# Transposing the activations of tiles 5 to 11 by DMA instead of on TensorE, in a gated Fourier and spatial-gating encoder layer

**Profile.** One profiled execution on the slowest core, in us unless ns is written; L12 is line 12 of the kernel. 1 busy time (PEld: TensorE's weight loads), 2 busy tenths in 40 slices (PEclk: granted clock), 3 DMA queues, 4 the chain that ended last, 5 costly groups with the idle time before them and its releaser, 6 DMA issues.

```text
span 1270.5 us, 19981 instructions; the slowest of 8 cores (1264.0 to 1270.5 us)
## 1 busy us (share of the span) xinstructions
PE 1222.7 (96%) x6504; PEld 587.9 (46%) x6504; DVE 627.7 (49%) x945; ACT 483.2 (38%) x818; POOL 349.5 (28%) x430
## 2 busy tenths in 40 slices
PE   6798999999999999989999999999999999999997
PEld 1354454444444455545444444444444444444443
DVE  0383265364756578844435434443446444344434
ACT  1483312323423368743332333243323423333322
POOL 0221132730522332203713213213128122132121
PEclk9899999999999999999999999999999999999999
DMA  8999895234426297656312212121262112121111
GB/s 273 265 254 186 167 170 164 67 116 147 156 80 208 77 302 266 194 164 137 100 50 67 84 50 84 67 90 60 84 136 86 72 62 95 50 84 67 64 70 67
DMA packets 57331, 158.21 MB, mean 125 GB/s; under 512 B 6026, under 2 KB 18698, under 8 KB 56078
## 3 DMA queue, kind: packets, MB, share of 16 engines
q1 hardware_dynamic: 46814, 130.58, 31.2%
q0 software_dynamic: 9120, 17.96, 9.2%
q10 hardware_dynamic: 1296, 8.40, 1.9%
HBM read 143.41 MB, written 31.47 MB: 138 GB/s over the span
## 4 chain that ended last, share of the span: by engine, by line
PE 84%; DMA 8%; DVE 2%; POOL 2%; issue 2%; ACT 1%; ACTq 0%; SPq 0%; DVEq 0%; POOLq 0%
PE ps L680 42%; PE ps L607 13%; PE ps L490 6%; PE ps L778 6%; PE ps L772 6%; PE ps L690 5%; PE ps L447 3%; DMA arena<-w_ada 2%; DMA arena<-Gd 2%; DMA arena<-w_out 2%; DMA arena<-xA 1%; POOL arena L783 1%; POOL arena L675 1%; DMA Gd<-arena 1%; PE ps L500 1%
## 5 line engine op out<-in xcount | busy, mean ns | idle before, releaser
L680 PE MATMUL ps<-arena 128*128 128x512 bf16 x2688 | 602.6, 380 | 2.4 <-DVE arena L729 1.7
L680 PEld LDWEIGHTS ps<-arena 128*128 128x128 bf16 x2688 | 262.1, 98 | 318.3 <-issue 8.0
L764 ACT ACTIVATE arena<-ps 128x512 bf16<-128x512 f32 x192 | 113.2, 596 | 282.8 <-PE ps L680 257.6
L783 POOL TENSOR_TENSOR arena<-arena 128x512 bf16<-128x512 bf16 x84 | 116.3, 1384 | 248.5 <-DVE arena L781 248.5
L775 DVE TENSOR_TENSOR arena<-ps,arena 128x512 bf16<-128x512 f32 x96 | 66.3, 691 | 223.1 <-PE ps L772 223.1
L607 PE MATMUL ps<-arena 128*128 128x512 bf16 x768 | 171.3, 379 | 4.0 <-DVE arena L783 1.5
L408 POOL TENSOR_TENSOR stat<-stat,eps_sb 128x1 f32<-128x1 f32 (+1 forms) x114 | 29.2, 256 | 380.9 <-ACT arena L615 298.6
L612 DVE TENSOR_TENSOR arena<-ps,arena 128x512 f32<-128x512 f32 x96 | 66.0, 691 | 126.8 <-PE ps L607 126.8
L607 PEld LDWEIGHTS ps<-arena 128*128 128x128 bf16 x768 | 74.6, 98 | 93.2 <-issue 5.5
L427 DVE TENSOR_SCALAR arena<-arena,stat 128x1024 bf16<-128x1024 f32 x96 | 81.6, 876 | 60.1 <-POOL stat L410 59.8
L421 ACT ACTIVATE arena<-arena 128x1024 bf16<-128x1024 f32 x96 | 101.2, 1054 | 22.9 <-DMA arena<-xA 16.9
(11 more groups left out here) (80 smaller groups left out, 936.9 us busy)
## 6 DMA issues: line engine op xcount, KB each, us to landing
arena<-xB SPq DMA_DIRECT2D x96, 512.0 KB, 4.4
arena<-xA SPq DMA_DIRECT2D x48, 512.0 KB, 6.3
yu<-arena SPq DMA_DIRECT2D x48, 512.0 KB, 2.8
arena<-w_ada SPq DMA_DIRECT2D x24, 512.0 KB, 5.6
arena<-w_in POOLq DMA_DIRECT2D x9, 1024.0 KB, 17.9
arena<-w_ada ACTq DMA_DIRECT2D x8, 1024.0 KB, 23.7
Gd<-arena SPq DMA_DIRECT2D x48, 128.0 KB, 5.0
arena<-Gd SPq DMA_DIRECT2D x12, 512.0 KB, 8.1
```

The costliest lines, as they stand in the source:

```text
L680: S.pe([lambda e, kc=kc: e.matmul(ps[b][:], lhsT=w_in_sb[:, sec, kc, col:col + 128], rhs=tb.hT[:, kc, :], start=(kc == 0), stop=(kc == 7)) ...
L764: S.op("act", lambda e, b=b, so=so: e.activation(out=bv(so, 512), in_=ps[b][:], func=AF.Sigmoid), reads=[("ps", b)], writes=gk(so, 1024))
L783: S.op("pool" if dmc < 7 else "dve", lambda e: e.tensor_tensor(out=tb.mg[:, dmc, :], in0=tb.mg[:, dmc, :], in1=bv(sl[1], 512), op=ALU.add) ...
```

**Timings so far.**

- median of 3 runs: 1279.31 us (1278.76 to 1287.62)
- profiled execution: time, span of its slowest core: 1272.01 us, 1270.5 us
- spans of the eight cores: 1264.0 to 1270.5 us
- TensorE busy in matmuls: 1222.7 us (96% of the span)
- VectorE, ScalarE, GpSimd busy: 627.7, 483.2, 349.5 us
- granted TensorE clock, mean of a core: 0.992 to 0.995
- DMA: 158.21 MB, mean 125 GB/s; a load of `xB` (512 KB) lands in 4.4 us
- share of the chain that ended last, PE: 84%

**Computes.**

```python
h = rmsnorm(x, norm_g) * (1.0 + scale[:, None, :]) + shift[:, None, :]
z = h @ w_in                                            # (B, S, 4608)
a, ga, u, v, gb, ma, mb = jnp.split(z, IN_SPLITS, axis=-1)
y_a = fourier_branch(a, w_fmix, b_fmix) * jax.nn.silu(ga)
y_b = sgu_branch(u, v, sgu_ln_g, sgu_ln_b, w_s, b_s) * jax.nn.silu(gb)
merged = jax.nn.sigmoid(ma) * (y_a @ w_pa) + jax.nn.sigmoid(mb) * (y_b @ w_pb)
out = merged @ w_out
return x + gate[:, None, :] * out
```

**Patch.** From tile 4 on, each chunk of the next tile is transposed by one DMA from the staging buffer into hT as soon as it has been scaled; hT alternates between two buffers (the second is section A of w_in, which is not read any more then). Before the output matmuls VectorE applies scale and shift in place, in eight operations of 128x512. The staging buffer uses two slots of its four, and the gate row that had lain in section A moves to the other two. In these tiles, the first output group of eight matmuls is issued as seven, which wait for merged blocks 0 to 6, and one, which waits for block 7 too; this holds for tile 11 as well.

```diff
-    def x_sq(k, j):
+    def x_sq(k, j, jr=None):
+
+        jr = j if jr is None else jr
         si = stat2(1)
-        sq_op(k, si, xsr[:, j, :], gk(O_XSR + 2048 * j, 2048))
+        sq_op(k, si, xsr[:, jr, :], gk(O_XSR + 2048 * jr, 2048))
         rstd(1, stat[:, 0, si:si + 1], stat[:, 1, si:si + 1], [("st", si)], [("st1", si)])
-        return lambda: scale_op(k, j, si, O_XSR)
+        return lambda: scale_op(k, jr, si, O_XSR)
+
+    def dma_t(j, jr, off):
+
+        S.dma("sp", [lambda e: e.dma_start_transpose(out=hview(off)[:, :, j * 128:(j + 1) * 128], in_=xsr[:, jr, :])],
+              "s_tr%d" % j, reads=gk(O_XSR + 2048 * jr, 2048), writes=[("hraw", off, j)] + (gk(off, 8192) if j == 0 else []))
+
+    def modulate(off, slot):
+        hT = hview(off)
+        for kc in range(8):
+            S.op("dve", lambda e, kc=kc: e.tensor_scalar(
+                out=hT[:, kc, :], in0=hT[:, kc, :], scalar1=Gtab[:, kc, slot:slot + 1], scalar2=modT[:, kc, slot:slot + 1],
+                op0=ALU.mult, op1=ALU.add),
+                reads=[("hraw", off, j) for j in range(4)] + ["Gtab", "modT"], writes=gk(off + 1024 * kc, 1024))
...
-    def out_chunk(tb, T, j, k):
+    def out_chunk(tb, T, j, k, split=False):
...
-            S.pe([lambda e, b=b, dmc=dmc, half=half: e.matmul(
+            mm = [lambda e, b=b, dmc=dmc, half=half: e.matmul(
                 ps[b][:], lhsT=tb.mg[:, dmc, j * 128:(j + 1) * 128], rhs=w_out_sb[:, dmc, half * 512:(half + 1) * 512],
-                start=(dmc == 0), stop=(dmc == 7)) for dmc in range(8)],
-                reads=gk(tb.m, 8192) + woutk, writes=[("ps", b)])
+                start=(dmc == 0), stop=(dmc == 7)) for dmc in range(8)]
+            cut = 7 if split and half == 0 else 0
+            if cut:
+                S.pe(mm[:cut], reads=gk(tb.m, 1024 * cut) + woutk, writes=[("ps", b)])
+            S.pe(mm[cut:], reads=gk(tb.m, 8192) + woutk, writes=[("ps", b)])
...
+    O_GATE = O_XSR + 4096
...
-        ntb = TB()
+        ntb = TB(h=O_WIN) if T >= 4 and T % 2 == 0 else TB()
+        byd = T >= 4
...
                 if dmc in (1, 2, 4, 5):
                     j = (0, 0, 1, 1, 2, 3)[dmc]
                     sc.pop(0)()
+                    if byd:
+                        dma_t(j, j % 2, ntb.h)
                     if j + 2 < 4:
                         x_load(j % 2, rowsB(nxt, j + 2))
                     else:
                         out_load(T, j, OS[j])
                 if dmc in (0, 1, 3, 4):
                     j = (0, 1, 1, 2, 3)[dmc]
-                    sc.append(x_sq(j % 2, j))
+                    sc.append(x_sq(j % 2, j, j % 2 if byd else None))
...
-            fe2(ntb.h, nxt // 4)
-            out_chunk(tb, T, 0, OS[0])
+            if byd:
+                modulate(ntb.h, nxt // 4)
+            else:
+                fe2(ntb.h, nxt // 4)
+            out_chunk(tb, T, 0, OS[0], split=byd)
```

More of the change, by code:

```diff
@@ L287, in build_nc @@
                 + ["s_w%d" % k for k in range(9)] + ["s_gw%d" % k for k in range(16)]
-                + ["s_g2_%d" % k for k in range(NG2)])
+                + ["s_g2_%d" % k for k in range(NG2)] + ["s_tr%d" % k for k in range(4)])
     sems = {n: es.enter_context(nc.semaphore(n)) for n in semnames}
@@ L663, in gate_store @@
               "s_gr", reads=gk(XS[k], 4096), writes=[("gate_d", u)])
+    O_GATE = O_XSR + 4096
     def gate_fetch(u):
-        S.dma("sp", [lambda e: e.dma_start(out=fv(O_WIN, 1024), in_=dram_ap(gate_d, u * D, [[0, 128], [1, D]]))],
-              "s_gb", reads=[("gate_d", u)], writes=gk(O_WIN, 4096))
+        S.dma("sp", [lambda e: e.dma_start(out=fv(O_GATE, 1024), in_=dram_ap(gate_d, u * D, [[0, 128], [1, D]]))],
+              "s_gb", reads=[("gate_d", u)], writes=gk(O_GATE, 4096))
     def w_out_load():
@@ L1061, in build_nc @@
                 for k in ((0, 1) if dmc == 0 else (dmc + 1,)):
-                    gate_mul(O_WIN, k)
+                    gate_mul(O_GATE, k)
             merge(tb, dmc)
@@ L1100, in build_nc @@
             for j in range(4):
-                out_chunk(tb, T, j, OS[j])
+                out_chunk(tb, T, j, OS[j], split=(j == 0))
                 if j:
```

**Estimate beforehand.** TensorE was taken as the bound from tile 4 on. Five tile ends at about 1.0 us each, about 1 us at the last tile and none at tiles 4 and 8 summed to 5 to 7 us: 1274 us, range 1268 to 1300.

**Outcome.** Change in run time: -0.59%.

| | before | after |
|---|---|---|
| median, 11 runs each, same chip | 1281.53 us | 1274.35 us |
| ratio of after to before, 95% interval | | 0.9941 (0.9923 to 0.9960) |
| profiled execution: time, span of its slowest core | 1272.01, 1270.5 us | 1273.23, 1271.7 us |
| TensorE busy in matmuls | 1222.7 us | 1222.0 us |
| ScalarE busy | 483.2 us | 464.8 us |

A forecast was written before the change was run, and what follows sets the result against it.

The forecast's parts named there:

- a sum of 5 to 7 us: Total gain forecast from the tile ends from tile 4 on, including the last tile.
- The transposes hid a wait, and the cut lets TensorE start 0.8 us after the merges: At tile ends, 1.78 us of transposes covered waits for blocks 6 and 7; seven matmuls last until block 7 is there.
- About 1.0 us at each of five tile ends, 1 us at the last tile: Gain of about 1.0 us each at five tile ends, and about 1 us by the cut at the last tile.
- No gain at tiles 4 and 8: At these tile ends the output group already waited 1.37 us for GpSimd's late block 6, which the cut doesn't avoid.
- Nothing worse than no gain at tile 8: At tile 8's end the forecast had no gain, after a 1.37 us wait for block 6, and named no loss.
- A transpose lands in 4 to 7 us: Landing time assumed for a 256 KB DMA transpose, which no row priced; a plain 512 KB load lands in 4.4 us.
- the slack of 7.8 us for the squares: Chunk 3's squares on ScalarE need chunk 1's transpose, two staging slots being used; 7.8 us lie between issue and need.
- The strongest way to slower: Transposes take 10 to 12 us or more, TensorE loses 3 us at seven tiles, about 1295 us; over 1% slower 0.30.

The follow-up runs named there:

- the first profile: Profile of the changed kernel from its first runs, with nothing further changed; measured 1274.35 us, ratio to before 0.9941.
- the second: Profile of the changed kernel run again as it is, on another chip; measured 1268.37 us beside 1273.38 us before, ratio 0.9960.

**Why the prediction was right.**

A time of 1274 us in a range of 1268 to 1300 us was forecast, from a sum of 5 to 7 us; 1274.35 us was measured, with a ratio of 0.9941 (0.9923 to 0.9960). That the time itself came within 0.4 us is in part luck: it depends on the chip (on another the changed kernel took 1268.37 us and the kernel before 1273.38 us), and two misses, one for and one against the change, are told below. The gain and its mechanism are what was right.

The main cause: between a tile's last merge matmul and its first output matmul TensorE spent 1.79 us, as long as the 32 transposes take, and under them lay a wait of 1.71 us for the last merged block. Taking the transposes out and letting seven matmuls start before that block shortens it to 0.86 us, the wait for the block before it. With the DMA transposes alone the ratio to before was 1.0004 (0.9994 to 1.0014) and each end but tile 8's lasted 1.71 us; with the cut alone it was 0.9983 (0.9972 to 0.9994) and each end lasted 1.79 us, but for tile 8's and the last. Only together they bring the 0.93 us per tile.

- *The transposes hid a wait, and the cut lets TensorE start 0.8 us after the merges.* Right: 0.86 us in every core at tiles 4 to 7, 9, 10 and 11. Seven matmuls outlast the wait for the last block, as forecast.
- *About 1.0 us at each of five tile ends, 1 us at the last tile.* Right: 0.93, 1.20 at tile 9, and 0.85.
- *No gain at tiles 4 and 8, since GpSimd's block comes late.* Half right. The row of tile 8 was carried over to tile 4 without a look at it. Tile 4 ended as the others do, 1.79 us before and 0.86 us after: a gain of 0.93 us that was left out. Why GpSimd was in time there isn't shown. At tile 8 GpSimd does hold the output group for up to 3.3 us in some cores before as after.
- *Nothing worse than no gain at tile 8.* This was missed. The wait is the same, but TensorE is idle in it where it had transposed, and in most of the cores that idled for 2.7 us or more the 32 output matmuls took 8.5 to 10 us instead of 7.07 (in two of four in the first profile, in all four in the second). With 32 transposes of no use put back at this one place they took 7.07 us, and no core's clock fell there. On one chip, where the seven other ends give 6.7 us, 5.1 us were measured by the ratio, and 6.4 us with the filling; that difference is within the intervals.
- *A transpose lands in 4 to 7 us, and the slack of 7.8 us for the squares holds.* It landed in 3.1 us, and no square waited for one. The strongest way to slower, 10 to 12 us, was far off; it was weighed at 0.30 since no row had the price.

The 0.86 us that were left of a tile's end were a wait, too: with six matmuls of each half issued before the last two blocks are waited for, seven ends fell to 0 and the ratio to before was 0.9893 (0.9877 to 0.9909).

**What to carry to other kernels.**

Before work is taken off the engine that sets the pace, look at what would have held the next instruction: here 1.71 us of the 1.79 us came back as a wait as long as the output group asked for all its inputs at once. Have an accumulation wait for its last inputs piece by piece, and give it other work that is ready to go first; with twelve matmuls ahead of the late blocks, instead of seven ahead of the last one, the change was worth almost twice as much (ratio 0.9893 for 0.9941). And do not carry one stage's wait over to a like stage: read both.

**What the runs showed of the hardware.**

- A DMA transpose of a 128x1024 bf16 block from SBUF to SBUF took 1.22 us on the issuing queue and landed 3.1 us after its issue (median of 28), next to plain DMAs. From the end of tile 4 on TensorE waited for no DMA in any core; the loads of the rows (512 KB) landed in 4.8 us where they had landed in 4.4 us, and whether the transposes are the reason isn't shown.
- TensorE's granted clock fell to 0.50 (1.2 GHz) behind an idle time of 3.25 us within a stage otherwise fully busy, and 32 matmuls of 128x512 took 10.02 us instead of 7.07. At the ends of tiles it never fell behind an idle time of 2.2 us or less, though between two steps of tile 8 it fell once behind 2.13 us (in core 0 of the filled kernel, to 0.75 on average over the next 2.5 us). Between 2.7 and 3.1 us it went either way: with 2.74 us one core fell (8.75 us for the 32) and two others, with 2.73 and 3.07 us, did not. From 3.15 us on it fell in every core. The Trainium skill, TensorE: Matmul & The Clock Gate, Part 1, has a gate that halves the clock by how busy the engine has been of late; the trace agrees.
- The same eight operations of scale and shift take 2.67 us on VectorE in place in SBUF in bf16 (0.33 us each); before, from PSUM, four took 1.90 us there (0.48 us each) and the other four 2.79 us on ScalarE.
